# V of the first position with the contraction outermost, filler passes in the opening, normalizing pieces spread over more units

### What is the reference?

```python
h = rmsnorm(x, norm1_g)                  # x: (4, 4096, 1024) f32
q, k, v, f_logit, u, sv, gates = split(h @ w_in)   # 8 heads x 64
logf = log_sigmoid(f_logit + b_f)
y_a = forgetting_attention(q, k, v, logf) @ w_a    # causal, with summed logf
y_b = spatial_gating(gelu(u), gelu(sv), ...) @ w_b # 128-row windows
x = x + (sigmoid(g_a) * y_a + sigmoid(g_b) * y_b) @ w_o
x = x + square(relu(rmsnorm(x, norm2_g) @ w_up)) @ w_down
return rmsnorm(x, normf_g)
```

### Which lines change?

The load of WV is cut into four pieces, each with its own semaphore, and a unit of V waits only for the piece that holds its weights. For position 0 the four V units are replaced by one loop with the contraction outermost over four banks. A new function, warm(n), emits n passes of 512 columns over a tile of ones into a bank that nothing reads; it is called with 16, 12, 32 and 8 at the four places where TensorE is to wait for data in the opening. The squares of position 1 are no longer put between the V units. Before attention the ring leaves banks 0 to 3 earlier, the squares of position 2 are put later, and the load of position 4 moves into the list. In the list, the normalizing pieces of the later positions follow one or two to a half unit over more units than before, and units are moved across the borders of the lists of neighbouring positions.

```diff
@@ -299,6 +299,8 @@
             reg("sq%d" % kc, [(OFF_SQ + KB * kc, KB)])
         kst = [at("kst%d" % i, 512, BF16, OFF_KS + KB * i) for i in range(4)]
         astg = [at("astg%d" % i, 512, BF16, OFF_AS + KB * i) for i in range(2)]
+        for i in range(4):
+            reg("WV%d" % i, [(OFF_W + 2 * KB * i, 2 * KB)])
         WU, WSV = [at(n, 4096, BF16, OFF_W + 8 * KB * i) for i, n in enumerate(("WU", "WSV"))]
         lg = [at("lg%d" % i, 512, F32, OFF_X0 + 2 * KB * i if i < 20 else OFF_W + (16 + 2 * (i - 20)) * KB) for i in range(24)]
         Wg = [at("Wg%d" % i, 16 * 128, BF16, OFF_HP + 4 * KB * i) for i in range(2)]
@@ -405,7 +407,8 @@
         xload(0, "sp")
         ld("pool", onesb[:], cst_d[:, 256:384], B("onesb"))
         ld("pool", wf[:], wf_d[:, :], B("wf"))
-        ld("pool", WV[:], wproj_d[0], B("WV"), [B("xb03")])
+        for i in range(4):
+            ld("pool", WV[:, i * 1024:(i + 1) * 1024], wproj_d[0][:, i * 1024:(i + 1) * 1024], B("WV%d" % i), [B("xb03")] if i == 0 else [])
         xload(1)
         ld("pool", WK[:], wproj_d[1], B("WK"))
         ld("pool", WQ[:], wproj_d[2], B("WQ"))
@@ -417,6 +420,7 @@
         for kb in range(2):
             ld("pool", KpT[kb][64 + NAUG:KROWS, :], kind_d[:, :], B("Ki%d" % kb))
             ld("pool", QpT[kb][64 + NAUG:KROWS, :], qind_d[:, :], B("Qi%d" % kb))
+        memset("dve", PT[0][:], 1.0, [B("PT0")])
         VP4 = VP[:, :].rearrange("p (b q c) -> p b q c", q=4, c=129)
         memset("dve", VP4[:, :, :, 64], 1.0, [B("VPo")])
         memset("dve", spt_all[:], 0.0, [B("spt%d" % i) for i in range(8)])
@@ -516,7 +520,7 @@
             gb = (4 * own + I) * 4 + blk
 
             def mms(pv, kc):
-                mm(ps(pv), hsl(pos, kc, blk * 128, 128), WV[:, kc * 512:(kc + 1) * 512], kc == 0, kc == 7, [hbuf(pos, kc), B("WV")], [PB[pv]])
+                mm(ps(pv), hsl(pos, kc, blk * 128, 128), WV[:, kc * 512:(kc + 1) * 512], kc == 0, kc == 7, [hbuf(pos, kc), B("WV%d" % (kc // 2))], [PB[pv]])
 
             def evict(pv):
                 pv4 = ps(pv).rearrange("p (q e d) -> p q e d", e=2, d=64)
@@ -756,24 +760,43 @@
             ld("sp", lnbT[:], lnbT_d[:, :], B("lnbT"))
             ld("sp", bsT[:], bsgu_d[:, :], B("bsT"))
 
+        def warm(n):
+            pb = fbank()
+            for _ in range(n):
+                mm(ps(pb), PT[0][:, 0:128], PT[0][:, 0:512], True, True, [B("PT0")], [PB[pb]])
+
+        warm(16)
         run(sq_q(0) + rms_q(0))
         flush_late()
         run(stt_q(0))
         xload(2)
-        run(v_q(0, 0) + v_q(0, 1) + sq_q(1) + v_q(0, 2) + v_q(0, 3) + f_q(0))
-        run(rms_q(1))
+        warm(12)
+        vb = [fbank() for _ in range(4)]
+        for kc in range(8):
+            for blk in range(4):
+                mm(ps(vb[blk]), hsl(0, kc, blk * 128, 128), WV[:, kc * 512:(kc + 1) * 512], kc == 0, kc == 7,
+                   [hbuf(0, kc), B("WV%d" % (kc // 2))], [PB[vb[blk]]])
+        for blk in range(4):
+            pv4 = ps(vb[blk]).rearrange("p (q e d) -> p q e d", e=2, d=64)
+            for e in range(2):
+                cp("dve", VP4[:, 16 + blk, :, 65 * e:65 * e + 64], pv4[:, :, e, :], [PB[vb[blk]]], [B("VP%d" % (16 + blk))])
+        run(f_q(0))
+        warm(32)
+        run(sq_q(1) + rms_q(1))
         flush_late()
         run(stt_q(1))
         xload(3)
-        run(v_q(1, 0) + f_q(1) + v_q(1, 1) + v_q(1, 2) + fin_tot(0) + v_q(1, 3))
+        warm(8)
+        run(v_q(1, 0) + v_q(1, 1) + f_q(1) + v_q(1, 2) + fin_tot(0) + v_q(1, 3))
         run(kq_q(0, 0, False) + fin_cum(0) + kq_q(1, 0, False) + kq_q(0, 1, False) + fin_tr(0, 0) + kq_q(0, 2, False) + fin_tr(0, 1) + fin_tr(0, 2))
         run(kq_q(0, 0, True))
         headload(0)
         headload(1)
-        run(weave(kq_q(0, 3, False) + kq_q(1, 1, False) + kq_q(1, 2, False) + kq_q(1, 3, False), sq_q(2), 1))
+        run(kq_q(0, 3, False) + kq_q(1, 1, False))
+        ring[:] = [5, 6, 7, 4]
+        run(weave(kq_q(1, 2, False) + kq_q(1, 3, False), sq_q(2), 2))
         run(kq_q(0, 1, True) + rms_q(2))
         run(weave(kq_q(0, 2, True) + kq_q(0, 3, True), stt_q(2), 2))
-        xload(4)
         flush_late()
         ring[:] = [5, 6, 7]
 
@@ -782,40 +805,48 @@
             qs = []
             if c == 1:
                 qs += weave(kq_q(o, 0, False) + kq_q(o, 0, True), sq_q(e), 2)
+                qs += ev(lambda: xload(o + 2))
                 qs += f_q(o) + rms_q(e)
-                qs += weave(v_q(o, 0) + kq_q(o, 1, False), stt_q(e), 2)
+                qs += weave(v_q(o, 0) + v_q(o, 1) + v_q(o, 2) + kq_q(o, 1, False), stt_q(e), 1)
+                vs = [v_q(o, 3)]
+            else:
+                qs += weave(kq_q(o - 2, 3, True) + [("pair", (c - 1, 3))] + kq_q(o, 0, False) + kq_q(o, 0, True) + v_q(o, 0), stt_q(e), 1)
+                qs += f_q(o)
+                vs = [v_q(o, 1), v_q(o, 2), v_q(o, 3)]
+            if c < 3:
                 qs += ev(lambda: xload(e + 2))
-            else:
-                qs += kq_q(o, 0, False) + v_q(o, 0)
+            qs += vs.pop(0)
             qs += f_q(e)
             qs += kq_q(e, 0, False)
-            qs += v_q(o, 1)
+            vs += [v_q(e, blk) for blk in range(4)]
+            qs += vs.pop(0)
             qs += fin_tot(c)
-            qs += v_q(o, 2)
+            qs += vs.pop(0)
             qs += fin_cum(c)
-            qs += v_q(o, 3)
+            qs += vs.pop(0)
             qs += kq_q(o, 1, False) if c > 1 else []
             for kind in range(3):
                 qs += fin_tr(c, kind)
-                qs += v_q(e, kind)
-            qs += v_q(e, 3)
+                if vs:
+                    qs += vs.pop(0)
+            while vs:
+                qs += vs.pop(0)
             qs += [("ready", c)]
             t1 = kq_q(e, 1, False) + kq_q(o, 1, True) + [("pair", (c, 1))]
-            t2 = kq_q(o, 2, False) + kq_q(e, 2, False) + kq_q(o, 2, True)
             if c < 3:
                 qs += weave(t1, sq_q(o + 2), 2)
                 qs += rms_q(o + 2)
-                qs += weave(t2, stt_q(o + 2), 2)
+                mix = []
+                for a_, b_ in zip(stt_q(o + 2), sq_q(e + 2)):
+                    mix += [a_, b_]
+                qs += weave(kq_q(o, 2, False) + kq_q(e, 2, False) + kq_q(o, 2, True) + kq_q(o, 3, False), mix, 2)
+                qs += [("pair", (c, 2))]
                 if c < 2:
                     qs += ev(lambda: xload(o + 4))
-                qs += [("pair", (c, 2))]
-                qs += weave(kq_q(o, 3, False) + kq_q(e, 3, False), sq_q(e + 2), 2) + f_q(o + 2)
+                qs += kq_q(e, 3, False)
                 qs += rms_q(e + 2)
-                qs += weave(kq_q(o, 3, True) + [("pair", (c, 3))] + kq_q(o + 2, 0, True), stt_q(e + 2), 2)
-                if c < 2:
-                    qs += ev(lambda: xload(e + 4))
             else:
-                qs += t1 + t2 + [("pair", (c, 2))]
+                qs += t1 + kq_q(o, 2, False) + kq_q(e, 2, False) + kq_q(o, 2, True) + [("pair", (c, 2))]
                 qs += kq_q(o, 3, False) + kq_q(e, 3, False) + kq_q(o, 3, True)
                 qs += [("pair", (c, 3))]
             return qs
```

### What did one profiled run look like?

The page is one execution under the profiler, slowest core; times in us unless marked ns, Lnnn a source line. Parts: engine busy times, 40 slices in busy tenths (PEclk is TensorE's granted clock), DMA queues, the critical chain, the costliest instruction groups (busy, mean ns, idle before and its releaser), DMA issues.

```text
span 1202.4 us, 22286 instructions; the slowest of 8 cores (1194.2 to 1202.4 us)
## 1 busy us (share of the span) xinstructions
PE 1135.3 (94%) x7624; PEld 562.6 (47%) x7624; DVE 501.6 (42%) x878; ACT 503.6 (42%) x692; POOL 242.0 (20%) x268
## 2 busy tenths in 40 slices
PE   3898989999999998998999999999999999999994
PEld 1345555565555554443444444444444444444441
DVE  2545543523221111676222276443334433344456
ACT  3233657878888886334222343111111111111343
POOL 3000000000001000446222103233333223332220
PEclk8889999999999999998999999999999999999998
DMA  7943551211244421201511553030303032130025
GB/s 191 230 122 104 130 134 52 61 47 44 69 90 74 98 45 25 39 2 43 115 27 27 102 187 71 1 71 1 70 1 71 14 57 38 34 71 1 1 88 193
DMA packets 33678, 85.42 MB, mean 71 GB/s; under 512 B 5392, under 2 KB 13680, under 8 KB 30032
## 3 DMA queue, kind: packets, MB, share of 16 engines
q0 software_dynamic: 9776, 45.86, 19.1%
q1 hardware_dynamic: 23504, 38.10, 11.1%
q10 hardware_dynamic: 288, 0.03, 0.0%
HBM read 99.88 MB, written 13.17 MB: 94 GB/s over the span
## 4 chain that ended last, share of the span: by engine, by line
PE 86%; DMA 4%; DVE 4%; ACT 3%; issue 2%; DVEq 0%; SPq 0%; ACTq 0%; POOLq 0%
PE pss L359 86%; ACT PT L363 2%; DMA xres<-xown 1%; DVE hprev L377 1%; DMA xbuf<-xown 1%; DMA QpT<-QT 1%; DMA WV<-wproj 1%; DVE x1T L371 1%; ACT sq L363 0%; DMA out<-ostg 0%; DVE ostg L377 0%; DVE hown L377 0%; DVE yst L371 0%; DVE QT L381 0%; DVE sig L371 0%
## 5 line engine op out<-in xcount | busy, mean ns | idle before, releaser
L363 ACT ACTIVATE PT<-pss 128x1024 bf16<-128x1024 f32 (+1 forms) x288 | 269.7, 974 | 90.0 <-PE pss L359 89.4
L371 DVE TENSOR_TENSOR x1T<-pss,x1T 128x512 f32<-128x512 f32 x256 | 176.3, 691 | 247.6 <-PE pss L359 219.9
L359 PE MATMUL pss<-aT,fdn 128*128 128x512 bf16 x1024 | 226.7, 379 | 0.6 <-DVE x1T L371 0.6
L359 PE MATMUL pss<-h2T,fup 128*128 128x512 bf16 x1024 | 226.2, 379 | 0.0
L363 ACT ACTIVATE rl<-pss 128x512 f32<-128x512 f32 x128 | 76.3, 597 | 333.3 <-PE pss L359 327.6
L371 POOL TENSOR_TENSOR aT<-rl 128x512 bf16<-128x512 f32 x128 | 133.7, 1045 | 265.4 <-ACT rl L363 252.1
L359 PE MATMUL pss<-QpT,KpT 86*128 86x512 bf16 (+3 forms) x640 | 167.7, 348 | 11.8 <-ACT PT L363 8.1
L359 PEld LDWEIGHTS pss<-aT,fdn 128*128 128x128 bf16 x1024 | 100.2, 98 | 121.6 <-issue 1.4
L359 PEld LDWEIGHTS pss<-h2T,fup 128*128 128x128 bf16 x1024 | 100.1, 98 | 120.9
L359 PEld LDWEIGHTS pss<-VP,PT 128*128 128x128 bf16 x2176 | 100.0, 97 | 58.4 <-issue 11.2
L359 PE MATMUL pss<-VP,PT 128*128 128x65 bf16 x2176 | 113.3, 193 | 5.9 <-DVE yst L371 5.5
(11 more groups left out here) (124 smaller groups left out, 1007.9 us busy)
## 6 DMA issues: line engine op xcount, KB each, us to landing
xbuf<-xprev POOLq DMA_DIRECT2D x16, 512.0 KB, 9.2
xres<-xown SPq DMA_DIRECT2D x32, 256.0 KB, 3.8
fup<-w_up POOLq DMA_DIRECT2D x8, 1024.0 KB, 10.5
fdn<-w_down POOLq DMA_DIRECT2D x8, 1024.0 KB, 10.3
out<-ostg SPq DMA_DIRECT2D x32, 256.0 KB, 2.1
xbuf<-xown POOLq DMA_DIRECT2D x12, 512.0 KB, 8.3
scrt<-kst SPq DMA_DIRECT2D x32, 128.0 KB, 2.6
KpT<-scrt SPq DMA_DIRECT2D x8, 512.0 KB, 5.5
```

Source lines behind the costliest of these rows:

```text
L359: S.op("pe", lambda e, a=(out, lhsT, rhs, start, stop): e.matmul(a[0], a[1], a[2], start=a[3], stop=a[4]), r, w)
L363: S.op("act", lambda e, a=(out, in_, func, scale): e.activation(out=a[0], in_=a[1], func=a[2], scale=a[3]), r, w)
L371: S.op(eng, lambda e, a=(out, in0, in1, op): e.tensor_tensor(a[0], a[1], a[2], a[3]), r, w)
```

### How fast was the old version?

| what | before |
|---|---|
| median of three runs | 1213.16 us |
| the profiled execution's own time | 1203.93 us |
| its span (slowest core) | 1202.4 us |
| TensorE (PE) busy | 1135.3 us, 94% |
| ScalarE / VectorE / GpSimd busy | 503.6 / 501.6 / 242.0 us |
| chain that ended last | PE 86%, DMA 4%, DVE 4%, ACT 3%, issue 2% |
| DMA, software queue / hardware queue | 45.86 / 38.10 MB |

### What was predicted before the run?

TensorE, busy in 94% of the span, was taken to bound the kernel. 4.5 of 6.8 us of clock plus 4.5 of 6.1 us of idle time, less 1 us for filler overrun, made 8 us: 1205 us, between 1197 and 1211.

### Did it help?

Change in run time: -1.1%.

The changed kernel takes 1197.91 us in the median of four runs (1197.34 to 1201.08), the kernel before 1213.04 us beside it. The ratio is 0.9892, 95% interval 0.9873 to 0.9911: 13.1 us less, between 10.8 and 15.4; the two medians, 15.1 us apart, lie within it. The prediction was 1205 us, 8 us less, with a range of 1197 to 1211 us.

What follows compares the result with a forecast made beforehand.

Steps and rivals of the forecast that it cites:

- V of position 0 begins near 18 us and ends near 25, and little of that is kept: Opening: V starts near 18 instead of 22.10 us; position 1's sum still ends at 33 to 35 us, before at 34.4.
- The fillers hold the clock, and the stretches from 40 to 50 and from 80 to 90 us give back about 4.5 us: Clock held by fillers: up to 4.0 us from 40 to 50 us, 2.8 from 80 to 90; 4.5 of 6.8 expected.
- The overrun of the fillers costs 1 us: Opening: filler passes run on past the wait they bridge, taking 1 us off the gain.
- The early ring removes most of the 2.9 us behind the evictions: First attention step: leaving banks 0 to 3 early removes most of its 2.9 us wait behind evictions queued on VectorE.
- Spreading removes much of the 3.2 us of idle time from 90 to 100 us: From 90 to 100 us: spreading the normalizing pieces on VectorE removes much of the 3.2 us in which TensorE idles.
- Nothing behind 110 us: The change acts on about the first 110 us; behind it no gain was counted and no slack to swallow the gain.
- Slower, if the fillers ran at half clock, near 1217 us: Opening: at 0.43 us each, 32 fillers take 13.7 us, delaying position 1's sum 7 us; chance of slower 0.08.

### Why was the prediction right in its direction and too small?

The kernel became 13.1 us faster (ratio 0.9892, interval 0.9873 to 0.9911); forecast were 8 us, and the time lay in the range, near its lower end.

**The main cause is the new order in which the normalizing pieces and the units of the later positions are issued during attention.** With the reordered lists and the earlier ring alone, and nothing of the new opening, the kernel took 0.9897 of the time before; with the new opening alone it took 0.9983. In the profiles both kernels, before and changed, reach the first exponential of attention at about the same time (76.6 and 76.2 us, means of eight cores); the first copy of a gate logit, when all positions are done, moves from 342.5 to 330.9 us. Idle TensorE between these marks fell by 7.8 us and the time lost to the clock (the length of a stretch times the share of the clock that was not granted) by 3.0 us.

It works in two ways. First, at the start of the list the waits for the normalized position 3 vanish (3.1 us on core 7): its pieces go over four units instead of two, and one more V unit lies between the last piece and the first reader, the forget logits. With the old start put back, those waits returned (2.6 us on core 7), the mean granted clock from 90 to 110 us fell from 1.00 to between 0.80 and 0.86, which means part of it at 1.2 GHz, and 6.1 us of the gain between the marks went. Second, later in the list the eviction that frees the one bank of the attention sums no longer stands behind six pieces (4.06 us) on VectorE: behind 110 us TensorE's waits for it fell from 5.2 to 1.6 us (means of the cores). With two pieces to a half unit in the new order of the units they stayed at 1.6 us, so here the order counts and not the single pieces; the old order of the later units was not put back by itself, so this part is read from the traces. The single pieces have another effect: with two to a half unit 4.0 us of the gain went, 2.2 us of it in a new wait for the loads of one head of attention.

The steps of the prediction:

- *V of position 0 begins near 18 us and ends near 25, and little of that is kept.* Nearly so: it began at 19.84 us and took 7.07 us (core 7), 2.3 us earlier than before, and nothing of that showed at the first exponential.
- *The fillers hold the clock, and the stretches from 40 to 50 and from 80 to 90 us give back about 4.5 us.* They do hold it in the opening: from 20 to 50 us 1.8 us are lost to the clock instead of 6.9, and from 40 to 50 us the mean clock rose from 0.60 to 0.83 (core 7). But next to none of it reaches the end. The 32 fillers ended 1.75 us after the squares that they were to bridge (core 7), and the load of position 1, behind four issues of WV instead of one, went with squares that came 0.6 us later in the mean of the cores (2.4 us on core 7). Without any filler the kernel took 0.9880 of the time before, no more than with them. From 80 to 90 us, behind the wait on the eviction of Q that stayed, the clock rose from 0.72 to 0.83 on core 7, but in the mean of the cores the loss from 76 to 90 us went from 1.1 to 1.7 us. This step failed, as a gain at the end: its error was to count clock as time without following the chain through the sum of position 1.
- *The overrun of the fillers costs 1 us.* It was mis-sized: 1.75 us on core 7, and in the mean of the cores the first exponential starts 1.6 us earlier without fillers, though kernels with the same code up to there differ by 1.3 us.
- *The early ring removes most of the 2.9 us behind the evictions.* It failed: 2.5 us remained in the changed kernel, at the first K unit behind the attention step instead of at the step itself, for the same eviction of Q behind the same pieces. With the lists and the ring but the old opening this wait was gone, and 1.7 us on the pieces of position 2 and 1.0 us on an eviction of K stood in its place, so little was to be had. By a count of the banks in the code, it is the four calls for fillers, each of which takes a bank, that bring the wait on Q back. With the ring alone the trace had no net gain where it acts; its timed ratio, 0.9963 with an interval from 0.9934 to 0.9993, is left unexplained, and so is how much of the timed gain of lists and ring is the ring's.
- *Spreading removes much of the 3.2 us of idle time from 90 to 100 us.* Right, and more: all 3.2 us went, and the loss of clock in the next 10 us (a mean of 0.87) with them.
- *Nothing behind 110 us.* This was the missing term. The lists run on to 342 us, and from 110 us on idle time fell by 4.1 us and lost clock by 0.7 us. The largest part were the waits for the eviction of the attention sums, up to 1.86 us each before (core 7).
- *Slower, if the fillers ran at half clock, near 1217 us.* It did not happen: 32 fillers took 7.07 us.

The forecast was 4.5 us of clock and 4.5 us of idle time, less 1 us. Measured between the two marks were 3.0 us of clock and 7.8 us of idle time, and ahead of the first mark 0.4 us in all. Of this, idle time and clock together, 6.0 us came from 76 to 110 us, and 4.8 us behind 110 us, which the forecast priced at nothing: the lists were priced at their first 30 us only. That the time still lay in the range is in part luck: the clock from 40 to 50 us and the ring, 6.9 of the 12.9 us that the forecast drew on, brought next to nothing at the end, and the unpriced stretch made up for them.

The clock behind a wait follows what the kernel does: on core 7, where TensorE idled 2.6 us between 90 and 100 us (the old start of the list), in waits of at most 1.1 us, the next 10 us ran at a mean of 0.80; where it did not idle, at 1.00. The Trainium skill, page "TensorE: Matmul & The Clock Gate", section "HAM oscillation — how this bites in real kernels", tells of a kernel whose waits for transfers between groups of matmuls send the clock back to its lower level, so that the passes behind them are slow too. The trace agrees in kind, with waits for VectorE that are shorter than that kernel's: with the old start of the list 2.9 us of idle time came with 3.4 us of clock in the mean of the cores, so a removed wait gave more than its own length.

### What carries over to other kernels?

Where elementwise pieces run on an engine that also evicts PSUM, look at which eviction stands behind a run of pieces and who waits for its bank, and put several matmul units between the last piece and its first reader; count the waits over the whole life of the list and not only at its start. Pieces that free a load buffer also set when the next loads start, so bunching them bunches the loads. Fillers that hold the clock pay only if the chain behind them is waiting for TensorE: ask which transfer or sum comes last, and let the fillers end before it. A filler that takes a bank from a shared ring shifts the banks of all that follows. Cutting a load into pieces delays whatever the same engine issues next: four pieces held GpSimd for 2.11 us where the whole load took 0.53.

### What did the runs show of the hardware?

Two things were not expected. A burst of four 512 KB loads issued within 5.2 us, instead of 8.0, went with a landing of 9.1 instead of 5.5 us for a 256 KB load, issued 0.7 us behind the first of them instead of 0.5 us ahead of it, and TensorE waited 3.3 us for that head of attention (core 1); the spread pieces also spread the reloads that they release. The share of the burst and that of the later issue were not separated. And 5.9 us lost to the lower clock from 20 to 50 us, without fillers, cost nothing that shows: the first exponential came at 74.6 us, against 76.2 with fillers and 1.8 us lost.
